# Opening the pinned PSUM bank of a retention head one chunk later, and a two-line DMA picture in the scheduler

### What does this kernel compute?

```python
def retention_chunk(S, q, k, v, lg):
    # S: (B,H,DK,DV) state before the chunk; q,k: (B,C,H,DK); v: (B,C,H,DV); lg: (H,)
    ...
    scores = jnp.einsum('bihd,bjhd->bhij', q, k) * decay
    o = jnp.einsum('bhij,bjhe->bihe', scores, v)
    q_dec = q * jnp.exp((idx + 1.0)[:, None] * lg[None, :])[None, :, :, None]
    o = o + jnp.einsum('bihd,bhde->bihe', q_dec, S)
    k_dec = k * jnp.exp((C - 1.0 - idx)[:, None] * lg[None, :])[None, :, :, None]
    S_new = jnp.exp(C * lg)[None, :, None, None] * S + jnp.einsum('bjhd,bjhe->bhde', k_dec, v)
    return S_new, o
...
y = (jax.nn.silu(g.astype(F32)) * o).astype(h.dtype) @ w_out      # o after rms_norm per head
...
xp = xp + yp
xs = xs + ys
xp = xp + swiglu(rms_norm(xp, norm_ffn[layer]), w_ffn_in[layer], w_ffn_out[layer])
xs = xs + swiglu(rms_norm(xs, norm_ffn[layer]), w_ffn_in[layer], w_ffn_out[layer])
```

### What does the change do?

In the scheduler's simulation of DMA, the one line `pipe` on which every transfer queued at 230 GB/s becomes two, one for GpSimd's queue and one for all others; a transfer that overlaps with the other line's work is made longer by the overlap, and so is the other. In the retention layer the last two lines of `sample_pre` (the pinned bank and the first matmul into it) become `sample_open`, called in the second chunk (`cidx == 1`), just ahead of the first sample step, in place of the end of the first chunk. The instructions are the same ones; their order and their banks may differ everywhere.

```diff
@@ schedule
-        pipe = [0.0]
+        pipe = [0.0, 0.0]
@@
             if o.is_dma:
                 t_eng[e] = st + (0.95 if e == "pool" else 0.1)
-                s0 = max(st + 1.6, pipe[0])
-                pipe[0] = s0 + o.nbytes / DMA_RATE
-                fin = pipe[0] + 0.5
+                me, ot = (0, 1) if e == "pool" else (1, 0)
+                s0 = max(st + 1.6, pipe[me])
+                d0 = o.nbytes / DMA_RATE
+                both = min(d0, max(0.0, pipe[ot] - s0))
+                pipe[me] = s0 + d0 + both
+                pipe[ot] += both
+                fin = pipe[me] + 0.5
@@ retention
             self.tt(sTm_s[0:NS, :], self.psf(si)[0:NS, 0:NS], sdec[0:NS, h % 2, :], ALU.mult, sk_ + [("sdec", h % 2)], ["sTm_s"])
+
+        def sample_open():
             osi, osk = self.bank(1, True)
             self.mm(self.psf(osi)[0:NS, :], sTm_s[0:NS, :], vs2[0:NS, 0, :], True, False, ["sTm_s", "vs2"], osk)
             return osi, osk
@@
+                if cidx == 1:
+                    osi, osk = sample_open()
                 if cidx > 0:
                     sample_step(h, cidx - 1, osi, osk)
@@
                 if cidx == 0:
                     if h == 0:
                         self.norm_tile(0, NT)
-                    osi, osk = sample_pre(h)
+                    sample_pre(h)
```

### Where does the old version spend its time?

The page is one execution under the profiler, slowest core; times in us unless marked ns, Lnnn a source line. Parts: engine busy times, 40 slices in busy tenths (PEclk is TensorE's granted clock), DMA queues, the critical chain, the costliest instruction groups (busy, mean ns, idle before and its releaser), DMA issues.

```text
span 2004.5 us, 30003 instructions; the slowest of 8 cores (1994.1 to 2004.5 us)
## 1 busy us (share of the span) xinstructions
PE 1886.5 (94%) x10850; PEld 876.3 (44%) x10850; DVE 1083.5 (54%) x1544; ACT 740.9 (37%) x1201; POOL 258.7 (13%) x463
## 2 busy tenths in 40 slices
PE   4889999989989989999999998989989999999998
PEld 1434444434434434444444444444444444444444
DVE  3668677767758754334334467665653333343444
ACT  3555454455446761111111155665665111111111
POOL 2211101101111120000000014332331000000000
PEclk9889999999989999999999999999999999999999
DMA  9745743653552450533024113000064031240113
GB/s 183 186 106 133 159 122 112 161 130 125 137 137 103 121 143 15 96 50 64 12 37 60 20 33 64 1 1 4 1 90 64 1 64 22 42 64 0 33 43 132
DMA packets 103823, 153.80 MB, mean 77 GB/s; under 512 B 6464, under 2 KB 56640, under 8 KB 103616
## 3 DMA queue, kind: packets, MB, share of 16 engines
q0 software_dynamic: 59920, 59.91, 20.3%
q1 hardware_dynamic: 43760, 91.97, 13.9%
HBM read 167.08 MB, written 48.76 MB: 108 GB/s over the span
## 4 chain that ended last, share of the span: by engine, by line
PE 84%; DVE 4%; issue 4%; ACT 4%; DMA 2%; POOL 1%; SPq 0%; DVEq 0%; ACTq 0%; POOLq 0%
PE PS L705 81%; ACT R L719 4%; PE PS L711 3%; DVE R L726 3%; DVE R L736 1%; POOL R L726 1%; DMA R<-w_ret_out 1%; DMA R<-w_ffn_in 1%; DMA ss_out<-R 1%; DMA R<-xp 0%; DMA R<-state 0%; POOL R L730 0%; SPq L203 0%; POOL R L203 0%; DVE R L740 0%
## 5 line engine op out<-in xcount | busy, mean ns | idle before, releaser
L705 PE MATMUL PS<-R 128*128 128x512 bf16 (+7 forms) x9568 | 1826.8, 353 | 61.0 <-ACT R L719 32.5
L705 PEld LDWEIGHTS PS<-R 128*128 128x128 bf16 (+3 forms) x9568 | 796.9, 99 | 997.2 <-issue 204.6
L726 DVE TENSOR_TENSOR R<-R,PS 128x1024 f32<-128x1024 f32 (+3 forms) x530 | 484.5, 921 | 616.8 <-PE PS L705 586.1
L719 ACT ACTIVATE R<-PS 128x512 bf16<-128x512 f32 (+7 forms) x674 | 413.0, 626 | 1088.8 <-PE PS L705 999.2
L719 ACT ACTIVATE R<-R 128x1024 bf16<-128x1024 f32 (+3 forms) x302 | 289.3, 972 | 137.1 <-DVE R L726 57.7
L726 DVE TENSOR_TENSOR R<-PS,R 128x1024 bf16<-128x1024 bf16 (+7 forms) x270 | 179.2, 682 | 171.9 <-PE PS L705 105.2
L711 PE MATMUL PS<-R 128*128 128x128 bf16 (+1 forms) x1282 | 127.0, 225 | 50.6 <-ACT R L719 31.3
L736 DVE SCALAR_TENSOR_TENSOR R<-PS,R 128x512 f32<-128x512 f32 (+2 forms) x224 | 137.8, 638 | 59.7 <-POOL R L726 35.7
L726 POOL TENSOR_TENSOR R<-R 128x1 f32<-128x1 f32 (+5 forms) x238 | 150.3, 638 | 108.9 <-DVE R L726 86.4
L736 DVE SCALAR_TENSOR_TENSOR R<-R,PS 128x1024 f32<-128x1024 f32 x124 | 147.7, 1217 | 27.6 <-PE PS L705 17.3
L711 PEld LDWEIGHTS PS<-R 128*128 128x128 bf16 (+1 forms) x1282 | 87.8, 101 | 124.3 <-issue 98.3
(11 more groups left out here) (19 smaller groups left out, 42.2 us busy)
## 6 DMA issues: line engine op xcount, KB each, us to landing
R<-state SPq DMA_DIRECT2D x64, 512.0 KB, 4.3
ss_out<-R SPq DMA_DIRECT2D x64, 512.0 KB, 3.0
R<-w_ffn_in POOLq DMA_DIRECT2D x16, 1024.0 KB, 11.5
R<-xp SPq DMA_DIRECT2D x16, 512.0 KB, 13.8
R<-w_ret_in POOLq DMA_DIRECT2D x8, 1024.0 KB, 12.1
R<-w_ffn_out POOLq DMA_DIRECT2D x8, 1024.0 KB, 9.6
yp<-R SPq DMA_DIRECT2D x16, 512.0 KB, 3.8
R<-w_ffn_in POOLq DMA_DIRECT2D x8, 768.0 KB, 8.9
```

Source lines behind the costliest of these rows:

```text
L705: o = self.P.op("pe", lambda e: e.matmul(real(out), lhsT=lhsT, rhs=rhs, start=start, stop=stop), reads, writes, dur=max(0.029, self._fsz(o ...
L719: return self.P.op("act", lambda e: e.activation(out=real(out), in_=real(in_), func=func, **kw), reads, writes, dur=(0.38 if "accum_out" i ...
L726: return self.P.op(eng, lambda e: e.tensor_tensor(out=out, in0=real(in0), in1=real(in1), op=op), reads, writes, dur=self._vd(out, eng))
```

### How long did it take before?

| | before |
|---|---|
| median of 3 runs | 2010.18 us (2004.47 to 2337.73) |
| the profiled execution, its own time | 2006.02 us |
| its span on the slowest core | 2004.5 us (cores 1994.1 to 2004.5) |
| mean granted TensorE clock of that core | 0.979 |
| TensorE busy | 1886.5 us, 94% |
| VectorE busy | 1083.5 us, 54% |
| ScalarE busy | 740.9 us, 37% |
| GpSimd busy | 258.7 us, 13% |
| chain that ended last | TensorE 84%, VectorE 4%, issue 4%, ScalarE 4%, DMA 2% |

### What was predicted before the run?

TensorE was taken to bound the kernel, so only holes in its stream and the halved clock behind them could be won: 2006 less 11 us for the late opening and 0 for the DMA picture gives 1995 us, range 1978 to 2011.

### Faster or slower?

Faster: a run takes 1.4% less time than it did.

| | before | after |
|---|---|---|
| median of 5 runs | 2008.5 us | 1979.18 us (1977.67 to 1981.57) |
| ratio of the runs | | 0.9856, 95% interval 0.9843 to 0.987 |
| the profiled execution, its own time | 2006.02 us | 1981.57 us |
| spans of the 8 cores | 1994.1 to 2004.5 us | 1966.0 to 1980.0 us |
| mean granted clock, median of the two dies | 0.980, 0.980 | 0.987, 0.989 |

The kernel is 29 us faster, 1.4%, where 11 us were forecast. (The median of before is 2 us lower than the one known at the prediction, since two more runs of it were made.) One of those five executions of before, the one at 2337.73 us, ran with the cores of one die at a lower granted clock, and the ratio leaves it out.

A forecast was written before the change was run, and what follows sets the result against it.

The forecast's parts named there:

- a bound of 22.7 us: Retention head starts: about 9.3 us of TensorE holes plus 13.4 us of full-speed work lost to the lowered clock.
- The mechanism of the opening: Head starts: until the pinned bank opens, no later bank is given out, so TensorE sits through the sample chain; about 9.3 us.
- I take half of the bound: Head starts: second-chunk work fills the holes, but part of the last head's loss stays; 11 us of about 22.7 won.
- I count 0: Kernel start, 26.1 us of waits for normalised tiles: the new DMA picture moves them a few microseconds either way, counted 0.
- the waits while VectorE and ScalarE drain the head before the last: Last head's start, ahead of the scores: this part of the loss stays despite the late opening; no separate size given.
- The forecast way to a slower kernel: Head starts: state loads placed too early, two holes of 6 us plus 4 us of clock each, cost 20 us; 2020 us.

### Why the prediction found the side and missed the size

What was measured: 29 us (2008.5 to 1979.2, ratio 0.9856). What was forecast: 11 us, from half of a bound of 22.7 us for the late opening, and nothing for the scheduler's new picture of DMA.

**The main cause.** The starts of heads 1, 2 and 3 of the retention layer. Idle time of TensorE and lost clock cost 30.9 us there before and 2.7 us after (three windows of 50 us, median of the cores): 28.2 us of the 29. This measure counts a little twice; by length, the stages from each head's start to the next are 25.6 us shorter. Both parts of the change work there, mostly on different waits. With the late opening alone the three starts cost 10.9 us, with the two-line DMA picture alone 17.1 us.

**The mechanism of the opening was right.** The prediction said that the pinned bank, asked for in the first chunk, keeps TensorE out of later work while the sample's scores wait for the rotation. On the core looked at, waits of 2.4 to 3.2 us in front of these scores or behind them stood in the kernel before and with the DMA picture alone. With the late opening alone they were gone in heads 1 and 2, and in head 3 the longest left was 1.4 us. They were also gone when the opening stayed and only the rule that holds back later banks was loosened; the three starts then cost 12.2 us.

**"I take half of the bound" was mis-sized.** The late opening was given 11 us, half of 22.7. Alone it made the kernel 8 us faster, which looks near, but by luck: the opening took 20.0 of the 30.9 us at the starts, and 10.1 us were lost again at the end of the retention layer, which the prediction didn't look at. At the starts the clock came back too: its share fell from 1.5, 3.5 and 7.0 us to 0.0, 0.0 and 0.8. The bound itself was low: the waits that it added up left out those of 0.83 and 0.92 us some 15 us later in heads 1 and 2, and of 1.78, 0.92, 1.55 and 0.81 us ahead of the scores in head 3.

**"I count 0" for the DMA picture was the failed step.** The prediction looked for its effect at the start of the kernel, where nearly nothing moved (the waits for the first tiles went from 26.1 to 22.7 us), and took the waits while VectorE and ScalarE drain the head before the last for something that stays: at the start of the last head, idle time and lost clock fell from 15.5 to 5.8 us with the picture alone, and to 1.1 with both parts. The picture acts at each later head. With one line for all transfers the scheduler believed that the first two state loads of head 1 land 18.2 us after their issue; they landed after 4.8 to 12.7 us (8 cores). So it put the first two sample steps behind the third chunk, back to back, and TensorE waited 0.83 and 0.92 us there while ScalarE converted the two states. With two lines it believes 9.1 and 9.3 us, and puts the first step one chunk earlier or more; these two waits are gone. (In head 1 the late opening alone leaves 0.49 and 0.73 us in their place.) With this part alone the kernel took 2000.45 us, ratio 0.9957 [0.9941, 0.9974], 9 us.

**The parts are worth more together than their times add up to**, 29 us against 8 and 9: each takes some 21 us off the kernel that has the other. At the starts they are not: 20.0 and 13.8 us alone, 28.2 us together. The difference is at the end of retention, where the late opening alone (2000.4 us) pays 10.1 us back: 19.8 us are lost there, 9.7 before, 8.7 with the full change. The old picture has the last two state loads land 13.7 us after their issue, beside the FFN's weights; in the kernel with the late opening alone they landed after 3.9 to 11.8 us (8 cores). With the late opening and the new picture for the last head and what follows only, the same place cost 8.2 us, so it is the picture that keeps this loss away. But with the old picture there and the new one before, for everything up to the start of the last head, it cost 13.6 us and not 19.8 (1986.03 us, 0.9906): a part comes from the order of what went before, and I haven't found by which step.

**Is it luck?** A list scheduler's order reacts to anything. With the rate of the picture moved from 230 to 226 GB/s the kernel took 1977.53 us, 0.9854, the same. One stir is no proof, but it speaks for a steady cause.

**Open:** counted over four places, the three head starts and the end of the retention layer, the kernel with the late opening and the new picture from the last head on won 20.7 us and in its measured time 4 us (0.9979 [0.9947, 1.001]; 9 by the medians). The kernel before with the rule on later banks loosened won 4.1 us in them and was 4 us slower. The account by places holds within 5 us for the other five kernels and fails for these.

The forecast way to a slower kernel, loads believed too early and new waits at the heads, happened in part. The new picture believes 9.1 to 9.3 us, and after, the loads took 6.1 to 14.0 us at the starts of heads 1 and 2. On five of the eight cores TensorE waits 1.0 to 3.0 us at the start of head 1 because ScalarE waits for a load. On the slowest core it is 3.0 us, with 3.5 us of clock, and the stage from the end of head 0 to that of head 1 takes 161.0 us there, against 156.4 at the median and 161.2 on that core before: the new wait eats what the change wins in this stage. Whether a picture nearer to the landings would win it back, no run tests.

### What carries over to other kernels?

Where a scheduler places work by its own estimate of a transfer, lay that estimate beside the landing in the trace, load by load: here a belief of 18.2 us against landings of 4.8 to 12.7 showed up as two steps done late and back to back, far from the transfer, and a belief of 9.1 as waits for the load on some cores only. So look at all cores, the slowest first. A change that touches a scheduler's beliefs acts wherever the belief was wrong, so its price is to be looked for at every such place, not at the most visible wait. And judge a change of order by the places it aims at as well as by the total: two of these kernels won 19 to 20 us at the head starts and paid half or more of it back at the end of the layer.

### What did the runs show of the hardware?

At these head starts the lost clock goes with the longest single hole more than with the sum of the holes. At the start of head 1 the late opening alone left 2.8 us idle, in pieces of 0.84 us at most, and lost no clock; the DMA picture alone left 4.0 us with one hole of 2.78 us on most cores, and lost 1.5 us. Idle sums that are alike: 5.1 us with a longest hole of 2.60 us lost 3.5 us at the start of head 2 before (median of the cores), and 5.5 to 5.8 us with a longest of 1.45 us lost nothing on four cores at the start of head 3 with the late opening alone. At the start of head 3 before, waits of 1.78, 0.92, 1.55, 0.81 and 3.22 us within 20 us went with a granted clock of 0.59 of its upper level, 2.4 GHz, as the mean of that window on the slowest core.

A 512 KB load on SyncE's queue took 3.5 us at its fastest and 3.9 us at the median of core 4 before, and 6.1 to 9.6 us on that core, 4.8 to 13.1 us over all eight, at the starts of heads 1 and 2, where 1.5 MB of weights were in flight on GpSimd's queue. On core 4 both loads of head 1 landed before the weights issued ahead of them: such a load is slowed beside the other queue, not put behind it.
